# Moving the early load of the first down piece behind the gate pieces in a mixture-of-experts trunk

### What is the reference?

```python
def swiglu(h, wg, wu, wd):
    return (jax.nn.silu(h @ wg) * (h @ wu)) @ wd      # wg, wu: 1024 x 3584, wd: 3584 x 1024, float32

def moe_swiglu(h, w_router, wg, wu, wd):              # top 2 of 8 experts
    t = h.reshape(B * S, D)
    logits = (t @ w_router).astype(jnp.float32)
    top_vals, top_idx = lax.top_k(logits, TOP_K)
    w = jax.nn.softmax(top_vals, axis=-1)
    gates = jnp.sum(jax.nn.one_hot(top_idx, N_EXPERTS) * w[..., None], axis=1)
    ...
        acc + g_e[:, None] * swiglu(t, wg_e, wu_e, wd_e)
```

### What does the change do?

The load into `second_down` in turns 3, 5 and 7 is issued after the eight gate pieces of its own item and ahead of the first up piece, by a helper. Its wait on `pieces_used` goes, since the waits of the gate pieces ahead of it cover it. In turn 3 the helper also loads the second down piece into `second_down_more`; it used to wait for up piece 1 and go to its place in the ring. The matmuls read what `AHEAD` says.

```diff
-    AHEAD.update({turn: (DOWN0,) for turn in (*range(3, TAIL, 2), TAIL + 1)})
+    AHEAD.update({turn: (DOWN0, DOWN0 + 1)[:2 if turn == 3 else 1] for turn in (*range(3, TAIL, 2), TAIL + 1)})
...
+            def load_ahead(pieces, ahead):
+                for n in ahead:
+                    mem = (second_down_more if n > DOWN0 else second_down[:, :]).rearrange("p (r n) -> p r n", n=D)
+                    sp.dma_start(mem, pieces[n]).then_inc(second_down_filled[n - DOWN0], 16)
+
             for turn in range(2, TAIL):
...
-                if ahead:
-                    sp.wait_ge(pieces_used, at - 2 * ITEM_PIECES + (DOWN0 + 1))
-                    sp.dma_start(second_down[:, :].rearrange("p (r n) -> p r n", n=D), pieces[DOWN0]).then_inc(second_down_filled[0], 16)
                 for n, source in enumerate(pieces):
+                    if n == UP0 and ahead:
+                        load_ahead(pieces, ahead)
                     if n not in ahead:
...
-            sp.dma_start(second_down[:, :].rearrange("p (r n) -> p r n", n=D), last[DOWN0]).then_inc(second_down_filled[0], 16)
             for n, source in enumerate(last):
+                if n == UP0:
+                    load_ahead(last, (DOWN0,))
                 if n != DOWN0:
```

### What did one profiled run look like?

The page is one execution under the profiler, slowest core; times in us unless marked ns, Lnnn a source line. Parts: engine busy times, 40 slices in busy tenths (PEclk is TensorE's granted clock), DMA queues, the critical chain, the costliest instruction groups (busy, mean ns, idle before and its releaser), DMA issues.

```text
span 1488.4 us, 26552 instructions
## 1 busy us (share of the span) xinstructions
PE 1465.2 (98%) x12092; PEld 939.7 (63%) x12092; DVE 516.2 (35%) x717; ACT 390.1 (26%) x461; POOL 37.5 (3%) x50
## 2 busy tenths in 40 slices
PE   9999999999999999999999999999999989999998
PEld 7888888888888888843654445644447533356346
DVE  7885754554457776630111101101010111010015
ACT  6576554434455666410000000000000000000004
POOL 0100000000000100120000000000000000000000
PEclk9999999999999999999999999999999999999999
DMA  9544455555545444789999999999999999999992
GB/s 340 195 137 163 168 198 191 189 186 197 170 174 196 150 151 182 278 358 419 424 422 426 427 426 426 420 427 427 424 427 425 426 426 427 426 425 413 429 398 82
DMA packets 79163, 468.61 MB, mean 315 GB/s; under 512 B 6652, under 2 KB 10380, under 8 KB 54476
## 3 DMA queue, kind: packets, MB, share of 16 engines
q1 hardware_dynamic: 78252, 465.92, 78.6%
q0 software_dynamic: 624, 0.74, 0.2%
q10 hardware_dynamic: 176, 0.27, 0.1%
HBM read 465.70 MB, written 1.07 MB: 314 GB/s over the span
## 4 chain that ended last, share of the span: by engine, by line
PE 91%; DMA 4%; DVE 4%; issue 1%; SPq 0%; ACT 0%; DVEq 0%; ACTq 0%
PE ps L1841 52%; PE ps L1829 11%; PE ps L1831 11%; PE ps L1830 11%; DMA ring<-in_w_moe_up 3%; PE ps L1836 1%; PE ps L1838 1%; PE ps L1837 1%; PE ps L1844 1%; DVE arena L1694 1%; DVE x L1681 1%; DMA raw<-in_w_in 1%; PE ps L2171 0%; DVE w_lo L1165 0%; PE ps L2012 0%
## 5 line engine op out<-in xcount | busy, mean ns | idle before, releaser
L1841 PE MATMUL ps<-ring,arena 128*32 128x448 f32 (+3 forms) x6252 | 632.0, 483 | 7.9 <-DMA ring<-in_w_moe_up 7.9
L1841 PEld LDWEIGHTS ps<-ring,arena 128*32 128x32 f32 (+1 forms) x6252 | 286.5, 115 | 344.7 <-issue 295.1
L1165 DVE TENSOR_TENSOR w_lo<-raw,w_hi 128x2048 fp32r<-128x2048 f32 x99 | 226.1, 2290 | 124.9 <-ACT w_hi L806 124.6
L1829 PE MATMUL ps<-w_hi,hT_hi 128*128 128x512 f32 (+1 forms) x632 | 246.9, 391 | 1.9 <-DVE w_lo L1789 1.2
L1831 PE MATMUL ps<-w_hi,hT_lo 128*128 128x512 f32 (+1 forms) x632 | 242.9, 384 | 0.0
L1830 PE MATMUL ps<-w_lo,hT_hi 128*128 128x512 f32 (+1 forms) x632 | 242.7, 384 | 0.0
L806 ACT ACTIVATE w_hi<-raw 128x2048 fp32r<-128x2048 f32 x99 | 189.3, 1914 | 110.9 <-PE ps L1831 105.6
L1694 DVE TENSOR_TENSOR arena<-arena,ps 128x896 f32<-128x896 f32 x20 | 21.8, 1088 | 427.4 <-PE ps L1841 427.4
L1829 PEld LDWEIGHTS ps<-w_hi,hT_hi 128*128 128x128 f32 x632 | 118.7, 188 | 28.2 <-issue 4.7
L1841 PE MATMUL ps<-arena 128*32 128x32 f32 (+9 forms) x2140 | 130.0, 338 | 5.4 <-DVE arena L1650 2.9
L1831 PEld LDWEIGHTS ps<-w_hi,hT_lo 128*128 128x128 f32 x632 | 118.8, 188 | 23.9
(11 more groups left out here) (322 smaller groups left out, 931.8 us busy)
## 6 DMA issues: line engine op xcount, KB each, us to landing
ring<-in_w_moe_gate SPq DMA_DIRECT2D x56, 1792.0 KB, 17.3
ring<-in_w_moe_up SPq DMA_DIRECT2D x56, 1792.0 KB, 18.9
ring<-in_w_moe_down SPq DMA_DIRECT2D x23, 2048.0 KB, 22.6
ring<-in_w_moe_down SPq DMA_DIRECT2D x30, 1536.0 KB, 21.4
raw<-in_w_in SPq DMA_DIRECT2D x37, 1024.0 KB, 6.8
raw<-in_w_dense_gate SPq DMA_DIRECT2D x14, 1024.0 KB, 5.1
raw<-in_w_dense_up SPq DMA_DIRECT2D x14, 1024.0 KB, 5.1
raw<-in_w_dense_down SPq DMA_DIRECT2D x14, 1024.0 KB, 4.8
```

Of the source, the lines that this page charges most:

```text
L1165: nc.vector.tensor_tensor(w_lo[:, n % SLOTS, :], raw[:, raw_at(n), :], w_hi[:, n % SLOTS, :].bitcast(F32), ALU.subtract).then_inc(low_read ...
L1829: nc.tensor.matmul(o, x_parts[0][x_cols], parts[0], start=first, stop=False)
L1841: return nc.tensor.matmul(o, lhsT, rhs, start=start, stop=stop, skip_group_check=second_in_bank)
```

### What were the times without the change?

| | before |
|---|---|
| median of 3 runs | 1491.03 us (1490.96 to 1491.06) |
| profiled execution | 1490.42 us, span 1488.4 us |
| TensorE (PE) busy | 1465.2 us, 98% |
| granted TensorE clock, mean | 0.999 |
| bytes moved | 468.61 MB, mean 315 GB/s |
| matmuls of L1841 on ring and arena | 632.0 us busy; idle ahead of them 7.9 us, all ended by a load of an up piece |
| rate in the slices from 670 us to 1451 us, 37 us each | 413 to 429 GB/s |

### What did the forecast say?

The stream of expert weights bounds the second half; the change reorders its bytes and removes none, so the terms sum to 0 at item 6's and item 8's last up piece: 1490.8 us, range 1489.2 to 1492.4.

### Faster or slower?

Run time stayed within half a per cent, up by 0.16%.

| | before | after |
|---|---|---|
| median | 1490.78 us (1489.38 to 1492.02, 20 runs) | 1492.75 us (1491.42 to 1496.01, 20 runs) |
| ratio after / before | | 1.0016, 95% interval 1.001 to 1.0022 |
| profiled execution | 1490.42 us, span 1488.4 us | 1492.51 us, span 1490.5 us |

The change makes the kernel 1.97 us slower: within 0.2%, but above the predicted range. The profiled execution after reaches item 3 0.9 us later than the one before (838.54 against 837.65 us), ahead of anything the change touches, so times of the two are compared from there or with that shift in mind.

The account below looks back on a forecast made before the run.

Parts of the forecast that it names:

- the bound: Second half: the expert weight stream sets the time, 208.99 us per pair of items at 421 GB/s; TensorE needs 204.36.
- the 3.7 us of extra bytes ahead of item 4's up pieces: Item 4: 1,536 KB more ahead of the up pieces; TensorE waits some 3.5 us, item 6's wait shrinks 4.4 to 0.9.
- Without the down piece the first gate piece should land near 931.6, still 3.4 us after the next issue: Item 4, the tightest place: first gate piece lands near 931.6 instead of 936.5, the next being issued at 928.17.
- small dips there at most, and small dips filled elsewhere: Item 4's gate pieces: the queue does not run empty, so the sum stays 0.
- The way to slower: Item 4: queue runs empty once by the moved piece's 2,048 KB, 5.0 us, giving 1496.0; slower by over 0.2%: chance 0.08.
- the sum: Change at item 6's and item 8's last up piece: 0, with the same bytes ahead, if the queue does not run empty.

Follow-up runs that it names:

- the four variants without loss: Against the kernel before: second down piece early alone, 1490.98 us; whole change, first down piece behind first gate piece, 1490.99; first moved in item 8, 1490.76; items 6 and 8, 1491.46.

### Why was the prediction wrong?

**What held: the bound.** The prediction said that the stream of expert weights bounds the second half, that a pair of items takes the stream 209 us against 204.4 for TensorE, and that reordering within a full stream moves waits but not the end. With the second down piece loaded early in item 4 and the first one left ahead of the gate pieces, TensorE waited 4.1 us in item 4, where it did not wait before, and 1.4 instead of 4.8 in item 6, and the kernel took 1490.98 us against 1491.02. So the 3.7 us of extra bytes ahead of item 4's up pieces cost nothing, as predicted.

**What failed: "Without the down piece the first gate piece should land near 931.6, still 3.4 us after the next issue".** From this the prediction took that the queue stays filled, with "small dips there at most, and small dips filled elsewhere". A lead of that size does not keep it filled:

1. This lead, from the issue of the second gate piece to the landing of the first, was 2.1 us with the whole change (929.06 to 931.12). But it was 4.1 us with the first down piece moved in all three items and the second one left in its old place, and 3.5 with it moved in item 4 alone, as forecast; these kernels lost 1.7 and 1.9 us all the same. So the step that failed is what was concluded from the lead, more than its size.
2. The lead was counted to the landing, the last of a load's 16 completions. With the whole change the earliest had come at 927.7, before the next issue. From 928 to 930 us the rate was 223 GB/s.
3. The start of a load was put at nothing. With the queue run down, the earliest completion of the second, fourth and sixth gate piece came 6.0 to 6.4 us after the issue in item 4 of the three kernels that lose (the whole change and the two just named), where pieces follow each other every 4.3 us at the full rate; so about 1.9 us went with the start, an estimate from these numbers. At the second gate piece of the whole change 1.0 us of it passed before the first packet.
4. One gap was looked at, and there are three: with the whole change 8.5 to 9.1 us pass without an issue ahead of the second, the fourth and the sixth gate piece. At the fourth and sixth the lead was 7.2 to 8.6 us in item 4 of the kernel before and of the four variants without loss, and 3.1 to 4.1 in the three that lose, and most of the delay of the last completions arose at the third to sixth gate pieces.

**The main cause of the 1.97 us: the first down piece is missing ahead of item 4's gate pieces, where it had held the queue of loads filled.** Without it the queue ran so short at three gaps between issues that the landings themselves came later, in a stream that bounds the kernel. With the first down piece moved in item 4 alone the kernel took 1492.75 us against 1490.9, about the loss of the whole change; moved in items 6 and 8 but not in item 4 it took 1491.46, not told apart from before; moved in all three, with the second down piece in its old place, 1492.71 against 1491.02, no more than item 4 alone. With the whole change and the first down piece put behind the first gate piece instead of the eighth it took 1490.99 us against 1491.02: the queue had its bytes again when the second gate piece was issued, and the loss was gone. In the profiled executions the 16,384 KB of the gate pieces and the first down piece took 42.7, 41.2 and 42.0 us in item 4 where the piece came last, from 16th completion to 16th, and 39.8 to 40.8 where it did not. The means, 42.0 and 40.5, differ by 1.5 us, the single kernels by 0.7 to 2.2; the medians of the same three kernels are 1.7 to 2.0 us above before. That leaves open how the short queue delays the last of the 16 completions, and by how much at each gap.

**Nothing pays it back.** The forecast hoped for dips filled elsewhere. Item 8's stretch did rise from 417 to 424 GB/s, and its gate pieces and first down piece took 39.9 us instead of 40.8 from 16th to 16th; but such stretches scatter from 39.3 to 41.0 us where nothing was moved. The loss in item 4 stays: item 8's last up piece landed 1.3 us later than before, counted from the start of item 3, in the profiled executions.

**The way to slower was named, and weighed too low.** The prediction gave the emptying of the queue in item 4 as the strongest way to slower, at its full 5.0 us and 1496.0 us. It happened, at 1.97 us. The term that the sum lacked is the start of a load after its issue, about 1.9 us, which the prediction set to zero. That it comes near the whole loss is not shown to be more than chance, as the delay of the last completions gathers over several pieces.

### What carries over to other kernels?

Where a stream of loads bounds the kernel, changing the order of its pieces is worth nothing by itself, but a piece issued early also holds the queue filled across the next gaps between issues. Before such a piece is moved, see at every gap how long after the next issue the load ahead of it lands, and leave room for the start of a load. Here leads of 4.3 to 8.7 us cost nothing that could be seen, and leads of 2.1 to 4.1 us at the three gaps of one item cost 1.7 to 2.0 us; where between them the loss begins was not tried. Place the piece no later than the gap that it bridges. A fall of the mean rate is no loss as long as the 16th completion of each piece keeps its spacing, 4.3 us here.

### What was not expected of the hardware?

The 16 completions of one load drift apart while the queue stays full: 2.3 us in item 1 and 9.9 in item 7 of the kernel before, at 419 to 427 GB/s in the page's slices. So the rate of a stretch and the landing of its pieces part company. With the first down piece moved in item 8 alone the stretch fell from 417 to 397 GB/s, the earliest completions took 46.1 us for it instead of 40.6, and the landings 39.4 instead of 40.8. A gap in the queue there drew the completions together, to a spread of 5.1 us, and cost nothing.

A likely source of the drift stands in the trace. The page before has a queue of instruction loads (packets, MB, share of 16 engines):

```profile
q8 instruction: 95, 1.56, 0.4%
```

Between 840 and 1360 us the 16th completion fell back by 0.5 to 1.0 us against the 1st eleven times. For eight of these the packet records show that the engine which completed last had just moved a 16 KB packet of this queue, in 1.07 to 1.11 us, and that its next packet of the weights took 1.0 to 1.1 us instead of 0.54 to 0.61. No run changes the instruction loads, so that they cause the drift is not shown.
